# Up product of an MLP as seven block products, its weights through four shared high-part places

## The chip, the cores and the metric

One Trainium2 chip, one core. The metric is device time in microseconds of one execution of the whole kernel, as the median of several runs.

## The reference

One encoder layer and a final norm, applied to two requests with shared weights: 512 and 256 tokens, so 768 rows of width 1024. All data are 32-bit floats. Attention and gates come first; the change concerns the rest of the layer:

```python
    x = x + mixed @ w_out
    h = rmsnorm(x, g_mlp)
    u = jnp.square(jax.nn.relu(h @ w_up))
    return x + u @ w_down
```

with w_up of 1024 x 4096 and w_down of 4096 x 1024, then a last rmsnorm.

## The kernel before, in words

**Split products.** Every large product is made of three matmuls per pair of operands. ACT copies an operand to a rounded type (its high part), DVE or POOL subtracts that from the operand (its low part), and TensorE adds high x high, high x low and low x high in PSUM. So each operand needs a "cut": one ACT copy and one subtraction with two SBUF inputs.

**The MLP** is worked off in eight steps of 512 columns of w_up (`MLP_STEPS`, L42; from L1131 on PE, with a loop of its own on each engine). The 768 tokens are two halves of 384 (`HALF`). A step has two halves of work:

- *Up* (L1017): for token half h and column chunk c, in the order of `UP_LATER` (L60; `UP_FIRST` in step 0), eight chunks k of the contraction, three matmuls each with 384 columns, into one of two `score_ps` banks. ACT takes the relu out of the bank (L1187), DVE multiplies relu and bank into a square (`square_up`, L1550) and stores it in `u_raw`.
- *Down* (L1032): the product of u (two token halves x two column halves) with a 512 x 1024 block of w_down is made with seven block products in place of eight. Operands are blocks A11 to A22 of u and sums S1 to S4 of them, and blocks B11 to B22 of w_down and sums T1 to T4 (`PRODUCTS`, L64). A unit is one product for one of three token rows r: six matmuls with 512 columns. `DOWN_ORDER` (L71) takes rows 0 and 1 together through all seven products, then row 2. Each unit ends in a PSUM bank (X, Y or Z, two of each) and DVE adds it into x2 (`add_down`, L1613); a later unit in the same bank waits for that add.

**Preparing operands.** SP loads the step's w_up rows as eight chunks of 256 KB into slots of a 16-slot ring and w_down as eight more (L776 to L802). ACT makes high parts (`cut_up` L1153, `cut_b` L1159, `cut_u` L1168) and POOL low parts (L815 to L856): eight ring chunks of 512, seven w_down blocks of 1024, four u blocks of 768 elements per partition. DVE makes the T sums (`sum_b` L1557), the S sums of u (`sum_u` L1577), and the low parts of S1 to S3 (`cut_u` L1596). The seven high parts of w_down and u each have a place of their own.

**What sets the order.** There is no planner at run time: each engine runs its own instruction list in order and waits on counting semaphores, so a wait holds up all that stands behind it on that engine. Up to the MLP the lists come from one list of steps made in `make_schedule` (L155 to L368): the last output products wo0 and wo1, six units each, with `norm2` (second rmsnorm of a tile), `turn2` (transposing a normed tile, four blocks at a time), `hi_up` (high part of a w_up chunk) and `up` between them. From step 0's down product on, each engine has a hand-written order.

**The end.** As rows of x2 are finished (`FINISHED`, `OUTPUT_AT`, L80 to L82), ACT and DVE make the last norm tile by tile and SP writes it out; the last tile is done in two halves.

## Time and profile before

| what | value |
|---|---|
| median of 3 runs (lowest to highest) | 1113.26 us (1112.84 to 1113.77) |
| profiled execution, first to last instruction (span) | 1110.7 us |
| mean granted TensorE clock in it | 0.999 of full speed |
| busy: PE, DVE, ACT, POOL | 1091.0, 617.8, 443.8, 449.0 us |
| first matmul of the MLP, last matmul of the kernel start at | 602.65 and 1102.92 us |
| MLP step (between first up matmuls of steps 2 and 3) | 62.31 us |

The profile shows one execution of this kernel; the runs are timed around the whole execution, so the median is 2.6 us above the span. Times in views are counted from the span's start. PE is TensorE's matmuls, DVE VectorE, ACT ScalarE, POOL GpSimd, SP the engine that issues most transfers. A matmul's own duration overlaps with the next one, so spacing of starts is what it costs.

### The profile page before, as it was taken

Reading aid. Unit: us, or ns where it says so; the run is one execution under the profiler, and the core shown is the slowest. Engines: PE = TensorE matmul, PEld = TensorE weight load, DVE = VectorE, ACT = ScalarE, POOL = GpSimd, SP = SyncE. Lnnn points to the kernel's source line nnn. Section 1 sums busy time; section 2 is a strip of 40 time slices with the busy share of each in tenths; the row PEclk is TensorE's granted clock in tenths of the full one; section 3 lists DMA queues with packets and bytes.
Section 4 is the critical chain, followed back from the end, with each engine's and each line's share of the span. In section 5 each row is a group of like instructions: output and inputs, shape, how many; then the busy total and the mean of one; then the engine's idle time right before and its main releaser. Section 6 shows DMA issues by size and latency. Waiting matters only on the chain.

```text
span 1110.7 us, 16639 instructions
## 1 busy us (share of the span) xinstructions
PE 1091.0 (98%) x6138; PEld 973.7 (88%) x6138; DVE 617.8 (56%) x1042; ACT 443.8 (40%) x873; POOL 449.0 (40%) x270
## 2 busy tenths in 40 slices
PE   7999999999999999999999999999999999999997
PEld 6877788888889999999788989899998989898995
DVE  6456544545553345124425866757575756657577
ACT  6626555555655312133225523334241424334323
POOL 4412011020112314143722757557373747557360
PEclk9999999999999999999999999999999999999999
DMA  9520110202020302032422031222222031222202
GB/s 302 180 62 15 30 48 1 78 1 77 1 72 8 101 16 95 1 96 76 189 76 75 2 104 50 76 76 76 76 74 77 1 111 40 77 74 76 76 0 113
DMA packets 46325, 77.09 MB, mean 69 GB/s; under 512 B 6721, under 2 KB 17345, under 8 KB 46273
## 3 DMA queue, kind: packets, MB, share of 16 engines
q1 hardware_dynamic: 43904, 72.09, 19.7%
q10 hardware_dynamic: 2368, 4.30, 1.0%
q8 instruction: 34, 0.56, 0.2%
q14 instruction: 19, 0.15, 0.0%
HBM read 73.17 MB, written 3.19 MB: 69 GB/s over the span
## 4 chain that ended last, share of the span: by engine, by line
PE 95%; DVE 3%; ACT 1%; issue 1%; DMA 0%; SPq 0%; DVEq 0%; ACTq 0%
PE unit_ps L867 13%; PE unit_ps L868 12%; PE unit_ps L869 12%; PE score_ps L869 8%; PE score_ps L868 8%; PE score_ps L867 8%; PE out_ps L1011 3%; PE unit_ps L1054 3%; PE unit_ps L1052 3%; PE unit_ps L1053 3%; PE turn_ps L987 3%; PE turn_ps L1052 2%; PE turn_ps L1053 2%; PE turn_ps L1054 2%; PE out_ps L1054 2%; PE out_ps L1052 2%
## 5 line engine op out<-in xcount | busy, mean ns | idle before, releaser
L816 POOL TENSOR_TENSOR ring_lo<-ring_whole,ring_hi 128x512 fp32r<-128x512 f32 x172 | 226.1, 1345 | 400.6 <-ACT ring_hi L1151 400.6
L867 PE MATMUL score_ps<-act_hi,ring_hi 128*128 128x384 f32 x512 | 171.3, 335 | 0.0
L868 PE MATMUL score_ps<-act_lo,ring_hi 128*128 128x384 f32 x512 | 171.1, 334 | 0.0
L869 PE MATMUL score_ps<-act_hi,ring_lo 128*128 128x384 f32 x512 | 171.1, 334 | 0.0
L867 PE MATMUL unit_ps<-ring_hi,act_hi 128*128 128x512 f32 x336 | 144.0, 428 | 1.4 <-DVE act_lo L1856 1.4
L868 PE MATMUL unit_ps<-ring_lo,act_hi 128*128 128x512 f32 x336 | 132.1, 393 | 0.0
L869 PE MATMUL unit_ps<-ring_hi,act_lo 128*128 128x512 f32 x336 | 132.0, 393 | 0.0
L835 POOL TENSOR_TENSOR ring_lo<-ring_whole,ring_hi 128x1024 fp32r<-128x1024 f32 x32 | 79.0, 2479 | 120.1 <-DVE tx_raw L1564 120.1
L1151 ACT ACTIVATE ring_hi<-ring_whole 128x512 fp32r<-128x512 f32 x172 | 103.1, 626 | 30.3 <-DMA ring_whole<-in_w_in 11.9
L867 PEld LDWEIGHTS score_ps<-act_hi,ring_hi 128*128 128x128 f32 x512 | 96.1, 188 | 0.3
L868 PEld LDWEIGHTS score_ps<-act_lo,ring_hi 128*128 128x128 f32 x512 | 96.1, 188 | 0.3
L869 PEld LDWEIGHTS score_ps<-act_hi,ring_lo 128*128 128x128 f32 x512 | 96.1, 188 | 0.0
L842 POOL TENSOR_TENSOR u_lo<-u_raw,u_hi 128x768 fp32r<-128x768 f32 x32 | 66.5, 2091 | 58.0 <-ACT u_hi L1174 58.0
L867 PEld LDWEIGHTS unit_ps<-ring_hi,act_hi 128*128 128x128 f32 x336 | 75.2, 224 | 16.6 <-issue 7.0
L867 PE MATMUL unit_ps<-act_hi,ring_hi 128*128 128x384 f32 x256 | 87.0, 340 | 0.2 <-DVE mix_part L1785 0.2
L869 PE MATMUL unit_ps<-act_hi,ring_lo 128*128 128x384 f32 x256 | 85.6, 335 | 0.0
L868 PE MATMUL unit_ps<-act_lo,ring_hi 128*128 128x384 f32 x256 | 85.6, 334 | 0.0
L869 PEld LDWEIGHTS unit_ps<-ring_hi,act_lo 128*128 128x128 f32 x336 | 75.2, 224 | 9.6
L1619 DVE TENSOR_TENSOR x<-x,unit_ps 128x512 f32<-128x512 f32 x96 | 63.7, 685 | 35.7 <-PE unit_ps L1054 34.5
L868 PEld LDWEIGHTS unit_ps<-ring_lo,act_hi 128*128 128x128 f32 x336 | 76.1, 226 | 7.8
L1554 DVE SCALAR_TENSOR_TENSOR u_raw<-score_ps,relu 128x384 f32<-128x384 f32 x64 | 35.4, 553 | 76.5 <-ACT relu L1187 76.5
L835 POOL TENSOR_TENSOR tx_lo<-tx_raw,tx_hi 128x1024 fp32r<-128x1024 f32 x24 | 66.6, 2774 | 25.3 <-DVE tx_raw L1568 14.9
(244 smaller groups left out, 2151.2 us busy)
## 6 DMA issues: line engine op xcount, KB each, us to landing
ring_whole<-in_w_up SPq DMA_DIRECT2D x64, 256.0 KB, 4.4
ring_whole<-in_w_down SPq DMA_DIRECT2D x64, 256.0 KB, 2.9
ring_whole<-in_w_in SPq DMA_DIRECT2D x48, 256.0 KB, 4.5
ring_whole<-in_w_in SPq DMA_DIRECT2D x64, 128.0 KB, 2.8
ring_whole<-in_w_out SPq DMA_DIRECT2D x16, 256.0 KB, 3.8
xT<-in_x_turned SPq DMA_DIRECT2D x16, 192.0 KB, 4.0
x_in<-in_x_prompt SPq DMA_DIRECT2D x4, 512.0 KB, 8.0
ring_whole<-in_w_a_out SPq DMA_DIRECT2D x16, 128.0 KB, 3.0
```

What stands on the lines that cost most here:

```text
L816: pool.tensor_tensor(ring_lo[:, slot, :], ring_whole[:, slot, :], ring_hi[:, slot, :].bitcast(F32), ALU.subtract).then_inc(lo_cut, 1)
L835: pool.tensor_tensor(operand(name, ring_lo, tx_lo), operand(name, ring_whole, tx_raw), operand(name, ring_hi, tx_hi).bitcast(F32), ALU.sub ...
L842: pool.tensor_tensor(u_lo[:, at], u_raw[:, at], u_hi[:, at].bitcast(F32), ALU.subtract).then_inc(u_ready_pool, 1)
L867: pe.matmul(out, sta[0], mov[0], start=first, stop=False)
L868: pe.matmul(out, sta[0], mov[1], start=False, stop=False)
L869: return pe.matmul(out, sta[1], mov[0], start=False, stop=last)
L1052: pe.matmul(out, u[0], hi[:, q, :], start=start and q == 0, stop=False, skip_group_check=True)
L1053: pe.matmul(out, u[0], lo[:, q, :], start=False, stop=False, skip_group_check=True)
L1054: last = pe.matmul(out, u[1], hi[:, q, :], start=False, stop=q == 1, skip_group_check=True)
L1151: act.activation(ring_hi[:, slot, :], ring_whole[:, slot, :], ACT.Copy).then_inc(hi_cut, 1)
L1554: dve.scalar_tensor_tensor(u_raw[:, BLOCK_AT[h, c // 2], c % 2, :], score_ps[v % 2][:, 0:HALF], 0.0, relu[:, v % 2, :], ALU.max, ALU.mult) ...
L1619: dve.tensor_tensor(part, part, bank_of[which][r % 2][:, :], ALU.add if plus else ALU.subtract)\
```

## The change

The up product gets the same treatment as the down product. In a step, w_up's 1024 x 512 block is cut in four blocks A11 to A22 (256 columns by 512 rows each), the normed and transposed tokens h in four blocks B11 to B22 (512 rows by 384 tokens); both get sums S1 to S4 and T1 to T4, and seven products of two column chunks x four chunks of the contraction take the place of eight column and token blocks x eight chunks. The token blocks and their sums are made and cut once; the weight blocks in every step.

- The results of the seven products are combined in PSUM (banks A and C collect several) and outside: ACT copies a partial sum out of PSUM (`keep`, six of 384 per step), DVE adds another bank to it (`add_up`, six). Relu and square are then both made by ACT in SBUF (`square`), where DVE made the square.
- All 14 weight operands of a step (seven for up, seven for down) have one operand of 1024 elements per partition. Their high parts pass through four places (`W_HI_SLOT`); ACT may refill a place only when the product that last used it is done. A low part replaces its raw block. The high parts of u blocks share four places too, and U_S4 shares its place with the low part of U_A11.
- SP loads eight blocks of 512 KB, each when the product that last read its place is done. The S sums of w_up for step i + 1 are made by DVE in step i's down half.
- The down product runs product by product over three rows for the first five products; the last two alternate, row by row (`DOWN_ORDER`). All results are added.
- Before the MLP: the w_up blocks are loaded when `mixed` is done, g_mlp after wo0, g_final at the end of the last up half; the weight sums of step 0 stand behind the fourth wo0 unit on DVE; the transposes of tile 3 stand inside the last wo1 unit, those of tiles 4 and 5 around the first two up products, and DVE and ACT make the token sums there.

The core of the diff (added lines with a little context; helpers that only wait on one semaphore, and the placement of the buffers, are left out):

```diff
--- before.py
+++ after.py
+U_A11, U_S1, U_S2, U_S3, U_A22, U_A12, U_S4 = range(7)
+U_LO_AT = [U_S4, U_S1, U_S2, U_S3, U_A22, U_A12, U_S4]
+U_HI_SLOTS = 4
+U_LO_POOL, U_LO_DVE = [U_A11, U_A22, U_A12, U_S4], [U_S1, U_S2, U_S3]
+PIECES = [(U_A11, 0), (U_A11, 1), (U_A22, 0), (U_A22, 1), (U_S1, 0), (U_S1, 1), (U_A12, 0), (U_A12, 1)]
+UP = [("A11", "B11", "A", True), ("A12", "B21", "E", True), ("S2", "T2", "A", False), ("S1", "T1", "C", True),
+      ("S3", "T3", "A", False), ("S4", "B22", "C", False), ("A22", "T4", "A", False)]
+DOWN = [("B11", "X", True), ("T1", "Y", True), ("T2", "X", False), ("T3", "X", False), ("T4", "X", False),
+        ("B21", "Z", True), ("B22", "Y", False)]
+ADDS = [(0, 0), (1, 1), (0, 1), (1, 1), (1, 0), (0, 0), (0, 1)]
+DOWN_ORDER = [(r, n) for n in range(5) for r in range(3)] + [(r, n) for r in range(3) for n in (5, 6)]
+UP_COUNT, DOWN_COUNT = 2 * len(UP), len(DOWN_ORDER)
+W_HI_SLOT = [0, 1, 2, 3, 0, 1, 2, 3, 0, 1, 2, 0, 1, 2]
...
+        if i == 3:
+            steps.append(("sum_up",))
+    steps.append(("load_gain",))
     for i in range(TILES):
+        if i == 5:
+            steps += [("part", "wo1", 5, 0, 4), ("turn2", 3, 0), ("turn2", 3, 1)]
         unit("wo1", i, TILES)
+        steps.append(("norm2", i))
         if i < 4:
+            steps += [("hi_up", i), ("norm2_late", i)]
+        if i == 4:
+            steps.append(("norm2_late", i))
         if 2 <= i < 5:
             steps += [("turn2", i - 2, 0), ("turn2", i - 2, 1)]
+    steps += [("turn2", 4, 0), ("norm2_late", 5), ("turn2", 4, 1), ("up", 0), ("turn2", 5, 0), ("turn2", 5, 1), ("up", 1)]
...
+        w_hi = [placed(RING_AT + j * BLOCK, f"w_hi{j}", [P, 1024], F32R) for j in range(4)]
...
+        up_bank = {"A": score_ps, "E": out_ps, "C": unit_ps}
+        down_bank = {"X": [out_ps[0], out_ps[1], turn_ps[0]], "Y": [turn_ps[1], unit_ps[0], unit_ps[1]],
+                     "Z": [score_ps[0], score_ps[1], score_ps[0]]}
...
+            sp.wait_ge(mixed_done, 16)
+            for name in ("A21", "A22", "A11", "A12"):
+                load_w(0, name)
             sp.wait_ge(unit_done, N_UNITS)
             for name in ("B11", "B12", "B22", "B21"):
+                load_w(0, name)
             with sp.Fori(1, MLP_STEPS) as i:
+                for name in ("A11", "A12", "A21", "A22"):
+                    sp.wait_ge(up_done, i * UP_COUNT + (2 * (W_HOMES.index(name) + 1) - UP_COUNT))
...
+            def cut_w(i, m):
+                home = W_HOMES[m]
+                pool.wait_ge(w_cut, i * W_COUNT + m + 1)
+                if m in (0, 1):
+                    wait_summed(pool, i, ("S3", "S4")[m])
+                elif m in (7, 8, 9):
+                    wait_summed(pool, i, ("T1", "T2", "T4")[m - 7])
+                pool.tensor_tensor(w_lo[home][:, :], w_raw[home][:, :], w_hi[W_HI_SLOT[m]][:, :].bitcast(F32),
+                                   ALU.subtract).then_inc(w_ready, 1)
...
+            def half_step(i):
+                for m in (6, 7, 8, 9, 10):
+                    cut_w(i, m)
+                cut_u(i, U_A22)
+                cut_u(i, U_A12)
+                cut_w(i, 11)
+                cut_u(i, U_S4)
+                cut_w(i, 12)
+                cut_w(i, 13)
+            for m in range(4):
+                cut_w(0, m)
+            cut_t("T2", 1, slice(0, 2 * P), 7)
+            cut_t("T2", 3, slice(2 * P, HALF), 11)
+            cut_t("T1", 2, slice(0, 2 * P), 11)
+            cut_t("T1", 4, slice(2 * P, HALF), 11)
+            cut_w(0, 4)
+            cut_w(0, 5)
+            cut_t("T4", 7, slice(0, HALF), 11)
+            cut_u(0, U_A11)
+            half_step(0)
+            with pool.Fori(1, MLP_STEPS) as i:
+                cut_w(i, 0)
+                cut_w(i, 1)
+                cut_w(i, 2)
+                cut_w(i, 3)
+                cut_u(i, U_A11)
+                cut_w(i, 4)
+                cut_w(i, 5)
+                half_step(i)
...
+            def up(i, n, first=False):
+                w, b, which, start = UP[n]
+                home, hi = W_HOMES[n], W_HI_SLOT[n]
+                pe.wait_ge(w_ready, i * W_COUNT + n + 1)
+                for c in range(2):
+                    if n == 0 and c == 0 and not first:
+                        pe.wait_ge(added, i * DOWN_COUNT + (down_at(2, 5) - DOWN_COUNT))
+                    if n == 3 and c == 0 and not first:
+                        pe.wait_ge(added, i * DOWN_COUNT)
+                    if n in (2, 4):
+                        pe.wait_ge(up_kept, i * 6 + (n - 2 + c + 1))
+                    if n == 5:
+                        pe.wait_ge(up_added, i * 6 + (2 + c + 1))
...
+                    last.then_inc(up_done, 1)
+            def down(i, r, n, first=False):
...
+                    pe.wait_ge(w_ready, i * W_COUNT + (7 + n + 1))
+                    if n in U_LO_POOL:
+                        pe.wait_ge(u_ready_pool, i * 4 + (U_LO_POOL.index(n) + 1))
                     else:
+                        pe.wait_ge(u_ready_dve, i * 3 + (U_LO_DVE.index(n) + 1))
+                if n == 0 and r == 2 and first:
+                    for half in range(2):
+                        pe.wait_ge(*free_of(turn_free, plan.turn_no[("turn2", TILES - 1, half)]))
+                if n == 1 and r > 0:
+                    pe.wait_ge(up_added, i * 6 + (4 + r))
+                if n in (2, 3, 4):
+                    pe.wait_ge(added, i * DOWN_COUNT + down_at(r, n - 1 if n > 2 else 0))
+                if n == 5 and r == 0:
+                    pe.wait_ge(relu_done, i * 8 + 8)
+                if n == 5 and r == 2:
+                    pe.wait_ge(added, i * DOWN_COUNT + down_at(0, 5))
+                if n == 6:
+                    pe.wait_ge(added, i * DOWN_COUNT + down_at(r, 1))
+                out = down_bank[which][r][:, :]
...
+            def cut_next(i, m):
+                slot = W_HI_SLOT[m]
+                wait_used(act, i, max(j for j in range(W_COUNT) if W_HI_SLOT[j] == slot))
+                cut_w(i + 1, m)
+            def cut_own(i, m):
+                slot = W_HI_SLOT[m]
+                wait_used(act, i, max(j for j in range(m) if W_HI_SLOT[j] == slot))
+                cut_w(i, m)
+            def cut_u(i, at):
+                act.wait_ge(u_squared, i * 8 + {U_A11: 2, U_A22: 4, U_A12: 8}.get(at, 6))
+                if at in (U_S1, U_S2, U_S3, U_S4):
+                    act.wait_ge(u_summed, i * 6 + {U_S1: 4, U_S2: 5, U_S3: 5, U_S4: 6}[at])
+                if at >= U_HI_SLOTS:
+                    act.wait_ge(down_done, i * DOWN_COUNT + down_end(at - U_HI_SLOTS))
+                act.activation(u_hi[at % U_HI_SLOTS][:, :, :], u_raw[at][:, :, :], ACT.Copy).then_inc(u_cut, 1)
+            def keep(i, n, c):
+                act.wait_ge(up_done, i * UP_COUNT + (2 * n + c + 1))
+                if n == 2:
+                    act.wait_ge(up_added, i * 6 + c + 1)
+                into = u_raw[U_A22][:, c, :] if n == 3 else kept[c][:, :]
+                act.activation(into, up_bank[UP[n][2]][c][:, 0:HALF], ACT.Copy).then_inc(up_kept, 1)
...
+            def up_half(i):
+                keep(i, 0, 0)
+                keep(i, 0, 1)
+                square(i, 0)
+                square(i, 1)
+                cut_own(i, 4)
+                keep(i, 2, 0)
+                keep(i, 2, 1)
+                cut_u(i, U_A11)
+                cut_own(i, 5)
+                keep(i, 3, 0)
+                keep(i, 3, 1)
+                cut_own(i, 6)
+                square(i, 2)
+                square(i, 3)
+                cut_own(i, 7)
+                square(i, 4)
+                cut_own(i, 8)
+                square(i, 5)
+                square(i, 6)
+                cut_u(i, U_S1)
+                square(i, 7)
+                cut_u(i, U_S2)
+                cut_u(i, U_S3)
+            def down_half(i):
+                cut_own(i, 9)
+                cut_own(i, 10)
+                cut_u(i, U_A22)
+                cut_own(i, 11)
+                cut_u(i, U_A12)
+                cut_own(i, 12)
+                cut_u(i, U_S4)
+                cut_own(i, 13)
...
+            cut_t("T2", slice(0, 2 * P), 6)
+            cut_t("T1", slice(0, 2 * P), 5)
+            cut_t("T2", slice(2 * P, HALF), 10)
+            cut_t("T1", slice(2 * P, HALF), 9)
+            cut_t("T3", slice(0, HALF), 12)
+            cut_t("B22", slice(0, HALF), 0)
+            cut_t("T4", slice(0, HALF), 11)
+            up_half(0)
+            down_half(0)
+            with act.Fori(1, MLP_STEPS) as i:
+                cut_next(i - 1, 0)
+                cut_next(i - 1, 1)
+                cut_next(i - 1, 2)
+                cut_next(i - 1, 3)
+                up_half(i)
+                down_half(i)
...
+            def add_up(i, v):
+                at, c = PIECES[v]
+                a, e, b = (up_bank[x][c][:, 0:HALF] for x in "AEC")
+                into = u_raw[at][:, c, :]
+                dve.wait_ge(up_done, i * UP_COUNT + (2 * (1, 4, 5)[v // 2] + c + 1))
+                dve.wait_ge(up_kept, i * 6 + ({U_A11: 0, U_A22: 4, U_S1: 2}[at] + c + 1))
+                if at == U_A22:
+                    dve.tensor_tensor(into, a, into, ALU.add).then_inc(up_added, 1)
                 else:
+                    dve.tensor_tensor(into, e if at == U_A11 else b, kept[c][:, :], ALU.add).then_inc(up_added, 1)
...
+                    out = dve.tensor_tensor(u_raw[U_S2][:, :, :], u_raw[U_A22][:, :, :], u_raw[U_S3][:, :, :], ALU.subtract)
+                else:
+                    dve.wait_ge(u_squared, i * 8 + 8)
+                    dve.wait_ge(u_summed, i * 6 + 5)
+                    dve.wait_ge(down_done, i * DOWN_COUNT + down_end(0))
+                    out = dve.tensor_tensor(u_raw[U_S4][:, :, :], u_raw[U_A12][:, :, :], u_raw[U_S2][:, :, :], ALU.subtract)
                 out.then_inc(u_summed, 1)
             def cut_u(i, at):
...
+            def up_half(i, first=False):
+                add_up(i, 0)
+                add_up(i, 1)
+                if first:
+                    cut_t("T3", 5)
+                    cut_t("B22", 6)
+                for name in ("T1", "T2", "T3", "T4"):
+                    sum_w(i, name)
+                for v in range(2, 5):
+                    add_up(i, v)
+                add_up(i, 5)
+                for n in range(5):
+                    sum_u(i, n)
+                cut_u(i, U_S1)
+            def down_half(i, more=True):
+                add_down(i, 0, 0)
+                add_down(i, 1, 0)
+                sum_u(i, 5)
+                cut_u(i, U_S2)
+                add_down(i, 2, 0)
+                cut_u(i, U_S3)
+                add_down(i, 0, 1)
+                add_down(i, 1, 1)
+                if more:
+                    sum_w(i + 1, "S1")
+                    sum_w(i + 1, "S2")
+                add_down(i, 2, 1)
+                for r in range(3):
+                    add_down(i, r, 2)
+                if more:
+                    sum_w(i + 1, "S3")
+                for r in range(3):
+                    add_down(i, r, 3)
+                if more:
+                    sum_w(i + 1, "S4")
+                for r in range(3):
+                    add_down(i, r, 4)
```

## Rows read from the trace of the kernel before

**Rows 1.** The page's head and its first part: busy time, share, instructions by engine.
```profile
span 1110.7 us, 16639 instructions
PE 1091.0 (98%) x6138; PEld 973.7 (88%) x6138; DVE 617.8 (56%) x1042; ACT 443.8 (40%) x873; POOL 449.0 (40%) x270
```
**Rows 2.** The page's fourth part: the chain that ended last, by engine.
```profile
PE 95%; DVE 3%; ACT 1%; issue 1%; DMA 0%; SPq 0%; DVEq 0%; ACTq 0%
```
**Rows 3.** Stretches: length; PE, PEld, DVE, ACT, POOL busy (x); clock; DMA share; GB/s.
```profile
729.27:791.58 62.31, 62.31 (x319) 56.95 (x318) 39.79 (x49) 21.20 (x30) 36.63 (x19) 1.00 0.20 67
729.27:762.56 33.29, 33.29 (x193) 33.29 (x192) 22.42 (x24) 13.03 (x18) 22.94 (x9) 1.00 0.10 35
762.56:791.58 29.02, 29.02 (x127) 23.66 (x127) 17.37 (x26) 8.17 (x12) 13.69 (x10) 1.00 0.31 105
```
**Rows 4.** PE's timeline: first up matmuls of steps 0, 2 and 3 (start, duration).
```profile
602.65 0.42 PE L867 MATMUL score_ps<-act_hi,ring_hi 128*128 128x384 f32 x1
...
729.27 0.34 PE L867 MATMUL score_ps<-act_hi,ring_hi 128*128 128x384 f32 x1
...
791.58 0.34 PE L867 MATMUL score_ps<-act_hi,ring_hi 128*128 128x384 f32 x1
```
**Rows 5.** POOL's cuts by line: least, median, greatest duration in ns.
```profile
L835 POOL TENSOR_TENSOR tx_lo<-tx_raw,tx_hi x24: 2400/2711/3322, 614.5 to 1056.7; 128x1024 fp32r<-128x1024 f32 x24
L842 POOL TENSOR_TENSOR u_lo<-u_raw,u_hi x32: 1841/1986/2620, 631.6 to 1078.3; 128x768 fp32r<-128x768 f32 x32
```
**Rows 6.** DVE's sums, cut and adds by line, columns as in rows 5.
```profile
L1564 DVE TENSOR_TENSOR tx_raw<-ring_whole x8: 1224/1224/1226, 609.6 to 1041.9; 128x1024 f32<-128x1024 f32 x8
L1592 DVE TENSOR_TENSOR u_raw<-u_raw x32: 544/551/2201, 632.0 to 1068.9; 128x384 f32<-128x384 f32 x32
L1600 DVE TENSOR_TENSOR u_lo<-u_raw,u_hi x24: 945/958/2645, 637.0 to 1074.0; 128x768 fp32r<-128x768 f32 x24
L1619 DVE TENSOR_TENSOR x<-x,unit_ps x96: 679/686/690, 642.3 to 1101.8; 128x512 f32<-128x512 f32 x96
```
**Rows 7.** ACT's high parts and relus by line, columns as in rows 5.
```profile
L1165 ACT ACTIVATE ring_hi<-ring_whole x32: 1042/1058/1065, 608.5 to 1054.2; 128x1024 fp32r<-128x1024 f32 x32
L1174 ACT ACTIVATE u_hi<-u_raw x56: 827/834/849, 622.7 to 1076.2; 128x768 fp32r<-128x768 f32 x56
L1187 ACT ACTIVATE relu<-score_ps x64: 467/491/495, 607.1 to 1074.3; 128x384 f32<-128x384 f32 x64
```
**Rows 8.** DMA issues: the slowest of 512 KB (count, KB each, median us to landing).
```profile
gain_fin<-in_g_final ACTq DMA_DIRECT2D x1, 512.0 KB, 11.0
```
**Rows 9.** DVE's timeline in the up half of step 2.
```profile
734.64 1.22 DVE L1568 TENSOR_TENSOR tx_raw<-ring_whole,tx_raw 128x1024 f32<-128x1024 f32 x1
735.77 1.22 DVE L1570 TENSOR_TENSOR ring_whole<-ring_whole 128x1024 f32<-128x1024 f32 x1
...
743.37 2.24 DVE L1582 TENSOR_TENSOR u_raw<-u_raw 128x384 f32<-128x384 f32 x1
```
**Rows 10.** POOL's timeline in the same stretch (in brackets: idle before, and what ended it).
```profile
735.94 3.31 POOL L835 TENSOR_TENSOR tx_lo<-tx_raw,tx_hi 128x1024 fp32r<-128x1024 f32 x1 [1.92 <-DVE tx_raw L1568]
...
742.78 2.42 POOL L835 TENSOR_TENSOR ring_lo<-ring_whole,ring_hi 128x1024 fp32r<-128x1024 f32 x1
745.14 2.73 POOL L835 TENSOR_TENSOR tx_lo<-tx_raw,tx_hi 128x1024 fp32r<-128x1024 f32 x1
```
**Rows 11.** DVE's timeline at the start of the MLP: tile 5's normed row.
```profile
605.24 1.29 DVE L1438 SCALAR_TENSOR_TENSOR xn<-x,rms,gain_mlp 128x1024 f32<-128x1024 f32 x1
```
**Rows 12.** The end's timeline: PE's last matmul.
```profile
1102.92 0.40 PE L1054 MATMUL turn_ps<-ring_hi,u_lo 128*128 128x512 f32 x1
```
**Rows 13.** PE's timeline at the start of the kernel (two matmuls a row).
```profile
5.66 1.22 PE L926 MATMUL turn_ps<-ring_hi,act_hi 128*128 128x512 f32 x2 [5.66 <-ACT ring_hi L1151]
...
8.39 1.02 PE L926 MATMUL turn_ps<-ring_hi,act_lo 128*128 128x512 f32 x2
9.24 0.63 PE L926 MATMUL score_ps<-ring_hi,act_lo 128*128 128x512 f32 x2
```

More of the change, by code:

```diff
@@ L82 @@
[L82 to L99 removed]
+RING_SHIFT = 4
+U_A11, U_S1, U_S2, U_S3, U_A22, U_A12, U_S4 = range(7)
+U_LO_AT = [U_S4, U_S1, U_S2, U_S3, U_A22, U_A12, U_S4]
```

612 lines of the change are left out of this document (296 added, 316 removed).

## The prediction, made before the changed kernel was run

> **What bounds the kernel now.** First the page's busy times: TensorE is busy for 98% of a span of 1110.7 us, no other engine over 56% [rows 1]. The chain that ended last agrees: 95% of it is PE [rows 2]. Then one steady MLP step, cut from one first up matmul to the next (729.27 to 791.58): PE is busy 62.31 of 62.31 us at clock 1.00, 33.29 in the up half and 29.02 in the down half, while DVE has 39.8, POOL 36.6 and ACT 21.2 us of work [rows 3, 4]. So a step costs its matmuls, 33.29/192 = 0.1734 us for one of 384 columns and 29.02/126 = 0.2303 us for one of 512, and everything else is hidden. The change takes matmuls away and adds to what is hidden; the question is whether the cover holds.
>
> **What is removed.** The up product goes from 8 x 8 x 3 = 192 matmuls to 7 x 2 x 4 x 3 = 168. 24 x 0.1734 = 4.16 us a step, 33.3 us in eight steps. The down product keeps its 126. With no wait anywhere a step would be 58.15 us and the kernel 1113.3 - 33.3 = 1080 us.
>
> **What is added, by engine, per step.** POOL cuts 14 blocks of 1024 elements and 4 of 768: 14 x 2.40 + 4 x 1.84 = 41.0 us undisturbed [rows 5]; before, its 36.6 us included being held up. DVE operations that read two SBUF tensors: 8 block sums at 1.22 (four are new), 5 of 768 at 0.95, 4 of 384 at 0.55, together 16.7 us [rows 6]; beside them 21 adds of 0.69 and 6 of about 0.56 that read PSUM, so 34.6 us in all. ACT: 14 x 1.06 + 7 x 0.83 + 22 (six kept sums, eight relus, eight squares) x 0.49 = 31.4 us [rows 7]. No engine is full, so busy shares alone would say "hidden". SP issues eight loads of 512 KB instead of sixteen of 256 KB, each behind the product that last read its place. The tightest is A22, free when the up half ends and read 11.4 us later (below); the slowest landing of 512 KB in the trace is 11.0 us [rows 8]. I cost the loads at nothing; without that cover a late microsecond goes straight into the chain below.
>
> **The row that decides.** Two DVE sums start at 734.64 and 735.77, 1.13 apart; the POOL cut issued at 735.94 lasts 3.31 us instead of 2.40, so it began when the second sum was done. The DVE sum at 743.37 lasts 2.24 instead of 0.55: it ends 0.41 after the POOL cut that began at 742.78 and lasted 2.42, and the next POOL cut, at 745.14, lasts 2.73 [rows 9, 10]. Adds out of PSUM never exceed 0.69 [rows 6]. So a DVE operation on two SBUF tensors and a POOL cut run one at a time, in turns. In such a row a POOL cut takes 2.36 (742.78 to 745.14), one of 768 scaled down 1.82, a DVE sum 1.10, one of 768 about 0.85, the tenth of a microsecond by which neighbours overlap taken off.
>
> **The schedule of a step**, t = 0 at its first up matmul; a product takes 24 x 0.1734 = 4.16.
>
> Up half. POOL's order is weights 0 to 3, then the low part of U_A11, then weight 4. ACT makes U_A11's high part behind keep(2, 1), which waits for the third product: 12.5 + 0.1 + 0.4 + 0.83 = 13.9. POOL then needs 1.84 + 2.40, so weight 4 is ready at 18.2, where PE wants it at 16.6: a wait of 1.6. Nothing covers it. The other weights come 2 us or more ahead. The half ends at 29.15 + 1.6 = 30.75.
>
> Down half. PE's first block (three rows, 4.15) ends at 34.9. DVE may write U_S4 only then, since that place held the low part of U_A11; ACT, queued behind the last squares, gives T2's high part at about 36. From 35.0 on DVE and POOL alternate without a gap: sum U_S4 0.85, cut U_S2 0.85, T2 2.36, cut U_S3 0.85, T3 2.36, sum S1 1.1, U_A22 1.82, sum S2 1.1, U_A12 1.82, T4 2.36, sum S3 1.1, U_S4 1.82, B21 2.36, sum S4 1.1, B22 2.4. DVE's seven are 6.95, POOL's eight 17.3, together 24.2: B22 is ready at 59.3. PE waits twice on this row. The fourth block needs the add of (0, 2), which stands on DVE behind sums S1 and S2 of the next step: 47.8 instead of 43.3. The unit (0, 6) needs B22: 59.35. The first wait is covered by the second. Five units of 1.38 remain: 59.35 + 6.9 = 66.2 us a step, against 62.3.
>
> Both ends for the unseen case of a long row of such turns: if POOL's cuts ran back to back with the sums beside them, 17.3 instead of 24.2 and a step of about 60.4; at the median of the held-up forms (2.71, 1.99) and full 1.22 and 0.96, it is 13.5 + 6.0 + 7.8 = 27.3 and a step of 69.3 [rows 5, 6]. I take 66.2: the rows nearest to it are turns of exactly these two kinds.
>
> The first step. Tile 5's normed row is written at 605.24 + 1.29 = 606.5 [rows 11]; the transposes and DVE's sums and ACT's copies per tile come after it, and I put the last ACT copy at 612.9 (seven DVE operations at 0.69 and a copy of 0.6, the transposes between). ACT then has seven T and B22 cuts of 7680 elements in all ahead of keep(0, 0): 7.2 us at 1.06 per 1024 less overlap. The third product waits for that keep: 620.6. Five products 20.8 and half a microsecond for weight 6: the down half begins at 641.9, 39.25 us after the old start at 602.65 [rows 4]. With one more microsecond for POOL's backlog, step 0 is p + 9.5, where p is the period (39.25 - 30.75 + 1.0). The last step has no sums for a next one: p - 4.4. The earlier loads of A blocks, the gain moved behind wo0 and SP's final gain, issued 36 us before use, lie beside matmuls: nothing.
>
> **The sum.** Start 602.65; eight steps 8p + 9.5 - 4.4; tail: now 1110.7 - 1103.15 = 7.55 from the last matmul (1102.92 + 0.23 [rows 12]) to the end, plus 0.8 as the last adds stand behind an output of 1.29; and 1113.26 - 1110.7 = 2.55 outside the span. That is 618.7 + 8p; at 66.2, 1148 us, 3.1% slower. The profiled execution agrees with the median but for those 2.55.
>
> **Rivals.**
> Cover holds in the down half (faster): POOL's cuts fill only their own waits and DVE's sums cost them nothing. p = 60.4, no gain in the last step: 618.7 + 4.4 + 8 x 60.4 = 1106. It decides below p = 61.8, that is if the 24.2 us row is 4.4 us shorter. For: POOL is idle for 25.7 us of a step now [rows 3]. Against: rows 9 and 10, and that ACT hands out high parts late, so POOL cannot start before 36.
> Everything hidden: 1080. It also needs weight 4 ahead of U_A11's cut, against POOL's order as written.
> The clock falls in the pauses (slower still). At the start of the kernel two matmuls of 512 columns take 0.85 us until 9.24, with PE running since 5.66 [rows 13], against 0.46 in the MLP: 3.6 us at 1.2 GHz, then 2.4. If the pause from 43.3 to 47.8 brings the lower level back for as long, the fourth block ends 1.7 later, which the 1.4 us that PE waits for B22 anyway nearly cover: 0.3 a step. If it lasts through blocks four and five, they end at 63.3 instead of 56.5, p = 72 and 1195 us. The Trainium skill (TensorE: Matmul & The Clock Gate, "HAM oscillation — how this bites in real kernels") says that long enough waits between bursts of matmuls make every burst begin cold; by that rule each step pays such a start. No pause inside the MLP stands in the trace of before to test it.
>
> **Numbers.** Turns of DVE and POOL set the step (p 62.5 to 69.5): 0.80. Clock lost through the blocks: 0.05. Down half covered: 0.11, of which 0.04 so close to break-even that it counts as no change. All hidden: 0.04. So faster 0.11, within 0.2% (2.2 us, about what a measurement of this kernel can tell) 0.04, slower 0.85. Range: p = 62.5 gives 1119, p = 69.3 gives 1173; I take 1118 to 1172, leaving out the two faster cases and the lost clock.
>
> **What would show it.** Right: PE's busy share falls to about 92%; in a step PE waits before the fifth up product on POOL (1.6), before the fourth down block on DVE's add (4.5) and before a unit near the end on POOL (1 to 2); block sums on DVE last 2 to 3 us where a cut runs; POOL has no gap between 36 and 59 us of a step; the first step's third product waits 6 us on ACT. Wrong: DVE sums at 1.22 beside running cuts, steps under 61.8, or PE without a wait in the down half. A granted clock under 1.00 in the down half would speak for the third rival.

## The result and the profile after

The changed kernel takes 1159.69 us (median of four runs, 1158.78 to 1161.29), the one before 1113.25 beside it: a ratio of 1.0416, 95% interval 1.0401 to 1.0431, so 4.2% slower. Forecast were 1148 us and 3.1%, in a range of 1118 to 1172. Two executions, one of e5 below (5942 us) and one of the kernel before (3121 us), took several times as long as the rest and are left out of the ratios.

The head of the page of the changed kernel, its busy times and the chain that ended last, against [rows 1, 2]:

```profile
span 1159.5 us, 16420 instructions
PE 1085.9 (94%) x5946; PEld 954.0 (82%) x5946; DVE 642.5 (55%) x1016; ACT 523.9 (45%) x984; POOL 532.5 (46%) x267
...
PE 68%; issue 12%; DVE 9%; POOL 7%; ACT 3%; POOLq 0%; DMA 0%; DVEq 0%; SPq 0%; ACTq 0%
```

PE has 192 matmuls fewer, but its busy share fell from 98 to 94% and its share of the chain from 95 to 68%. Its busy time fell by 5.1 us, where 33.3 us of matmuls were taken away: the mean granted clock is 0.981 instead of 0.999, which by estimate is (0.999 - 0.981) x 1159.5 = 21 us of longer matmuls. No other engine is over 55%: shares still say "hidden", the chain does not. What PE waited for (total us, times, longest):

```profile
PE out_ps L1150 <- DVE x L1787: 27.0, 7, 5.5
PE score_ps L1114 <- POOL lo_A L891: 11.8, 8, 1.8
PE score_ps L1114 <- ACT kept L1289: 6.1, 1, 6.1
...
PE out_ps L1150 <- POOL lo_T L891: 2.3, 8, 0.6
```

L1150 is the first matmul of a down unit, L1787 DVE's add, L1114 the first matmul of an up product. A whole later step, and the same cut at the first down matmul (columns as in [rows 3]):

```profile
955.76:1022.16 66.40, 59.88 (x296) 52.79 (x294) 42.52 (x44) 30.21 (x43) 45.80 (x18) 1.00 0.20 63
...
955.76:987.00 31.24, 29.80 (x170) 29.48 (x169) 12.07 (x13) 17.58 (x28) 21.08 (x9) 1.00 0.27 84
987.00:1022.16 35.16, 30.08 (x128) 23.30 (x126) 30.45 (x32) 12.63 (x15) 24.72 (x9) 1.00 0.14 45
```

The step has 6.5 us in which PE is idle, where the old step had none. POOL's 45.8 and DVE's 42.5 busy us hold time in which each stands still for the other. The row of turns in that down half: first DVE's part (block sums S1, S2, then adds; S3, S4), then POOL's.

```profile
993.66 2.56 DVE L1773 TENSOR_TENSOR u_lo<-u_raw,u_hi 128x768 fp32r<-128x768 f32 x1
...
997.35 2.23 DVE L1712 TENSOR_TENSOR raw_S<-raw_A 128x1024 f32<-128x1024 f32 x1
999.61 2.72 DVE L1716 TENSOR_TENSOR raw_S<-raw_S,raw_A 128x1024 f32<-128x1024 f32 x1
1002.26 0.67 DVE L1787 TENSOR_TENSOR x<-x,unit_ps 128x512 f32<-128x512 f32 x1
1002.86 1.27 DVE L1787 TENSOR_TENSOR x<-x,out_ps 128x512 f32<-128x512 f32 x2
...
1004.65 2.79 DVE L1718 TENSOR_TENSOR raw_A<-raw_A 128x1024 f32<-128x1024 f32 x1
...
1009.16 3.44 DVE L1722 TENSOR_TENSOR raw_S<-raw_A,raw_S 128x1024 f32<-128x1024 f32 x1
```

```profile
992.49 2.92 POOL L891 TENSOR_TENSOR lo_T<-raw_T,w_hi 128x1024 fp32r<-128x1024 f32 x1 [5.81 <-ACT w_hi L1260]
995.38 3.12 POOL L891 TENSOR_TENSOR lo_B<-raw_B,w_hi 128x1024 fp32r<-128x1024 f32 x1
998.46 5.56 POOL L906 TENSOR_TENSOR u_lo<-u_raw,u_hi 128x768 fp32r<-128x768 f32 x2
1003.97 2.40 POOL L891 TENSOR_TENSOR lo_T<-raw_T,w_hi 128x1024 fp32r<-128x1024 f32 x1
1006.32 2.84 POOL L906 TENSOR_TENSOR u_lo<-u_raw,u_hi 128x768 fp32r<-128x768 f32 x1
1009.11 5.75 POOL L891 TENSOR_TENSOR lo_B<-raw_B,w_hi 128x1024 fp32r<-128x1024 f32 x2
```

From 992.49 to 1014.86 POOL has no gap. A block sum is 1.22 alone [rows 6] and 2.2 to 3.4 here; the adds between them stay at 0.67, but the three that PE's fourth block needs stand behind S1 and S2 and run from 1002.86 on. PE's two longer pauses of that half (duration, then idle time before in brackets):

```profile
1003.59 0.50 PE L1150 MATMUL out_ps<-w_hi,u_hi 128*128 128x512 f32 x1 [3.59 <-DVE x L1787]
1015.08 0.50 PE L1150 MATMUL turn_ps<-w_hi,u_hi 128*128 128x512 f32 x1 [1.14 <-DVE x L1787]
```

The second ends 0.2 us after B22's cut did (1009.11 + 5.75 = 1014.86); the add that the profile names is not what unit (0, 6) needs.

### The profile page after: what moved, and what is told of

It reads as the page before. It is cut to its first block, busy times and chain, and to the rows that moved or that the text cites. A ratio compares the mean times of both kernels' runs of the same rounds, so it can differ in the third digit from the quotient of the medians.

```text
span 1159.5 us, 16420 instructions
## 1 busy us (share of the span) xinstructions
PE 1085.9 (94%) x5946; PEld 954.0 (82%) x5946; DVE 642.5 (55%) x1016; ACT 523.9 (45%) x984; POOL 532.5 (46%) x267
## 4 chain that ended last, share of the span: by engine, by line
PE 68%; issue 12%; DVE 9%; POOL 7%; ACT 3%; POOLq 0%; DMA 0%; DVEq 0%; SPq 0%; ACTq 0%
PE unit_ps L946 12%; PE unit_ps L948 11%; PE unit_ps L947 11%; POOL lo_S L891 3%; PE out_ps L1090 3%; POOL lo_A L891 3%; PE turn_ps L1066 3%; DVE x L1787 2%; PE out_ps L1150 2%; PE score_ps L1114 2%; PE out_ps L1151 2%; PE out_ps L1152 2%; PE score_ps L1117 2%; PE score_ps L1116 2%; PE score_ps L1027 1%
## 5 line engine op out<-in xcount | busy, mean ns | idle before, releaser
L868 POOL TENSOR_TENSOR ring_lo<-ring_whole,ring_hi 128x512 fp32r<-128x512 f32 x108 | 141.6, 1334 | 367.3 <-ACT ring_hi L1251 367.3
L891 POOL TENSOR_TENSOR lo_A<-raw_A,w_hi 128x1024 fp32r<-128x1024 f32 x32 | 78.2, 2444 | 71.0 <-ACT w_hi L1260 70.9
L891 POOL TENSOR_TENSOR lo_B<-raw_B,w_hi 128x1024 fp32r<-128x1024 f32 x32 | 89.8, 2813 | 21.3 <-ACT w_hi L1260 21.2
L891 POOL TENSOR_TENSOR lo_T<-raw_T,w_hi 128x1024 fp32r<-128x1024 f32 x24 | 65.4, 2726 | 45.9 <-ACT w_hi L1260 45.9
L1150 PE MATMUL out_ps<-w_hi,u_hi 128*128 128x512 f32 x128 | 57.0, 446 | 29.6 <-DVE x L1787 27.0
L1114 PE MATMUL score_ps<-a_hi_T,w_hi 128*128 128x384 f32 x192 | 66.7, 347 | 18.0 <-POOL lo_A L891 11.8
L1251 ACT ACTIVATE ring_hi<-ring_whole 128x512 fp32r<-128x512 f32 x108 | 63.7, 623 | 20.0 <-DMA ring_whole<-in_w_in 11.9
L1260 ACT ACTIVATE w_hi<-raw_B 128x1024 fp32r<-128x1024 f32 x32 | 33.6, 1051 | 81.4 <-PE turn_ps L1152 81.4
L1116 PE MATMUL score_ps<-a_lo_T,w_hi 128*128 128x384 f32 x192 | 66.1, 344 | 0.0
L1260 ACT ACTIVATE w_hi<-raw_A 128x1024 fp32r<-128x1024 f32 x32 | 33.7, 1053 | 65.7 <-PE score_ps L1152 42.9
```

The costliest lines, as they stand in the source:

```text
L868: pool.tensor_tensor(ring_lo[:, slot, :], ring_whole[:, slot, :], ring_hi[:, slot, :].bitcast(F32), ALU.subtract).then_inc(lo_cut, 1)
L891: pool.tensor_tensor(w_lo[home][:, :], w_raw[home][:, :], w_hi[W_HI_SLOT[m]][:, :].bitcast(F32), ALU.subtract).then_inc(w_ready, 1)
L1114: pe.matmul(out, whi[:, k, cols], a_hi[b][:, k, :], start=start and k == 0, stop=False, skip_group_check=True)
L1116: pe.matmul(out, whi[:, k, cols], a_lo[b][:, k, :], start=False, stop=False, skip_group_check=True)
L1150: pe.matmul(out, uhi, whi[:, q, :], start=start and q == 0, stop=False, skip_group_check=True)
L1251: act.activation(ring_hi[:, slot, :], ring_whole[:, slot, :], ACT.Copy).then_inc(hi_cut, 1)
```

## The experiments

Each run is the changed kernel with one edit, unless it says more, timed beside the kernel before on the same chip. "First" is the time from the first step's first up product to the second step's, "later" the same for the six steps behind it, from PE's timeline of the profiled execution. The edits are shown shortened: statements are joined by semicolons, dots stand for what is left out, and waits that an edit brings with it are not shown.

| run | total, us | ratio to before (95%) | first | later steps |
|---|---|---|---|---|
| changed kernel | 1159.7 | 1.042 (1.040 to 1.043) | 80.9 | 66.4 or 67.1, mean 66.63 |
| e1 POOL's order | 1148.9 | 1.032 (1.030 to 1.034) | 81.0 | 64.69 |
| e2 adds ahead of S1, S2 | 1174.6 | 1.055 (1.053 to 1.057) | 83.6 | 68.25 |
| e3 short cuts of B21, B22 | 1158.4 | 1.040 (1.038 to 1.042) | 82.4 | 66.1 or 67.1 |
| e4 e2 and e3 | 1172.0 | 1.052 (1.050 to 1.054) | 82.6 | 68.4 |
| e5 all sums last | 1136.7 | 1.021 (1.019 to 1.023) | 75.0 | 63.35 |
| e6 as e5, U cuts on DVE | 1155.0 | 1.039 (1.037 to 1.041) | 81.7 | 64.74 |
| e10 as e6, adds first | 1132.6 | 1.016 (1.014 to 1.018) | 78.5 | 62.64 |
| e7 first step | 1164.2 | 1.046 (1.044 to 1.048) | 86.4 | 66.5 |
| e11 first step, again | 1155.8 | 1.038 (1.036 to 1.039) | 75.0 | 66.6 |
| e8 all parts | 1135.1 | 1.020 (1.018 to 1.021) | 80.6 | 61.7, then 63.2 |
| e9 all parts, again | 1105.6 | 0.993 (0.992 to 0.995) | 72.8 | 59.23 |
| e12 as e9, U cuts on POOL | 1108.2 | 0.995 (0.994 to 0.997) | 71.9 | 59.0 to 59.9 |

**e1, POOL's order in the loop.**

```
                 cut_w(i, 3)
-                cut_u(i, U_A11)
                 cut_w(i, 4)
+                cut_u(i, U_A11)
                 cut_w(i, 5)
```

> POOL's order in the loop becomes weight 4, low part of U_A11, weight 5 (before: U_A11, weight 4, weight 5). Turns theory: the pause of 1.43 us ahead of the fifth up product goes in the seven later steps, the down half and its row of turns start that much earlier, and nothing behind gives it back: 7 x 1.43 = 10 us, so about 1150 against 1159.7. Rival, that a step lasts as long as all the turns of POOL and DVE together, wherever the pauses stand: the pause moves to another place and the time stays at 1158 to 1161.

1148.9: 10.8 us less, as the theory said. A later step lost 1.9 us, 0.5 more than PE's idle time of 1.43; by the spacing of starts (972.43 to 974.21 instead of 0.18) that pause cost 1.6. Total turns are the same, so "all turns of a step" is not what bounds it; where PE has to wait is.

**e2 and e4, adds ahead of S1 and S2; e3, short cuts.**

```
-                if more: sum_w(i + 1, "S1"); sum_w(i + 1, "S2")
                 add_down(i, 2, 1)
                 for r in range(3): add_down(i, r, 2)
-                if more: sum_w(i + 1, "S3")
+                if more: sum_w(i + 1, "S1"); sum_w(i + 1, "S2"); sum_w(i + 1, "S3")
```

```
+                cols = slice(0, 256 if m >= 12 else 1024)
-                pool.tensor_tensor(w_lo[home][:, :], ...
+                pool.tensor_tensor(w_lo[home][:, cols], ...
```

> DVE's adds of (2, 1) and of the three rows of the third block go ahead of the block sums S1 and S2, which then run right before S3. Turns theory: the pause of 3.6 us ahead of the fourth down block goes, but T4's low part still comes out of the same row at about 50.6 us of a step and B22's at 59.1, so PE waits about 3.3 us ahead of the fifth block instead and then for B22; the period stays at 66.4, the total at 1156 to 1160. Rival, that the adds standing behind the sums are what costs: 3.6 us in each of seven steps, about 25 us, so 1134.

> The low parts of B21 and B22 are subtracted by POOL in 256 of 1024 columns; the rest of each low part is set to zero by ACT, so that part of the computation is left out. The row of turns then ends 3.5 us earlier. Turns theory with two pauses that cover each other: the pause ahead of the fourth block is untouched and PE is busy from there to the end of the step but for up to 1.1 us, so 0 to 1.1 us a step, 1153 to 1160 in all, near 1158. Rival, that the end of the row (B22) alone sets the period: 3.5 x 7 = 24, so 1135.

> The adds ahead of the sums and the short cuts of B21 and B22 in one kernel (the same part of the computation left out). Turns theory: with the row's end 3.5 us earlier the pause for T4 ahead of the fifth block is the last one left, PE then runs on to the end of the step, the period falls to 63.2 to 64.0 and the total by 18 to 22 us to 1138 to 1142, though neither edit alone brings more than a few. Rival, that both edits act by themselves: the sum of what the two single runs gained.

e3 came out where it was expected, at 1158.4: a row that ends earlier brings nothing while an earlier pause keeps PE busy to the step's end (the mean of the later steps stayed at 66.63, at a clock of 0.95 to 0.97 in each). e2 missed both forecasts, at 1174.6. DVE's timeline of e2 shows why:

```profile
1009.07 2.56 DVE L1712 TENSOR_TENSOR raw_S<-raw_A 128x1024 f32<-128x1024 f32 x1
1011.67 3.28 DVE L1716 TENSOR_TENSOR raw_S<-raw_S,raw_A 128x1024 f32<-128x1024 f32 x1
1014.87 2.81 DVE L1718 TENSOR_TENSOR raw_A<-raw_A 128x1024 f32<-128x1024 f32 x1
1017.61 1.27 DVE L1787 TENSOR_TENSOR x<-x,out_ps 128x512 f32<-128x512 f32 x2
```

PE, at the start of the fifth block:

```profile
1018.34 0.80 PE L1150 MATMUL out_ps<-w_hi,u_hi 128*128 128x512 f32 x1 [5.83 <-DVE x L1787]
```

Three sums in a row, 8.6 us with the cuts that they take turns with, and behind them the adds that the fifth block needs. What I had followed was T4's low part, ready at 1013.87 (10.49 + 3.38 past 1000); PE began the fifth block at 1018.34, after 5.83 us, behind those adds: the wait had moved to the next item of the same queue. e4 (1172.0) then missed its forecast too, and came near its rival, the sum of what e2 and e3 changed alone (1159.7 + 14.9 - 1.3 = 1173.3): the pause ahead of the fifth block (5.8 us in its later steps too) comes from DVE's queue, not from the row's end. So the price of a stretched sum falls on whatever stands behind it on DVE.

**e5, all four sums behind the fifth block's adds.**

```
+                add_down(i, 2, 1)
+                for n in (2, 3, 4):
+                    for r in range(3): add_down(i, r, n)
+                if more:
+                    for name in ("S1", "S2", "S3", "S4"): sum_w(i + 1, name)
```

> The run with the adds ahead of S1 and S2 alone came out at 1174.6, not 1156 to 1160: PE's pause moved to the fifth down block and grew to 6.8 us, since S1, S2 and S3 then stood together ahead of the adds of the fourth block on DVE. Here all four block sums of the next step stand behind the adds of the fifth block. Turns theory: no add waits behind a sum, T4's low part is ready at 48.5 us of a step, B22's at 56.2 (three of the sums now fall behind it), the period is about 63 and the total 1130 to 1142. Rival, that only the order of DVE's queue costs and POOL's cuts are not held up: both pauses of the down half go, the period is 59.8 and the total about 1112.

1136.7 and a period of 63.35: the turns theory's 63, not the rival's 59.8. POOL's row in one of its steps is the reason; here it ends at 991.55, 55.2 us behind the step's start at 936.37, instead of 59.1:

```profile
973.10 2.90 POOL L891 TENSOR_TENSOR lo_T<-raw_T,w_hi 128x1024 fp32r<-128x1024 f32 x1 [5.81 <-ACT w_hi L1260]
...
986.80 4.75 POOL L891 TENSOR_TENSOR lo_B<-raw_B,w_hi 128x1024 fp32r<-128x1024 f32 x2
```

Those two last cuts took 5.75 beside a sum and take 4.75 without one.

**e6 and e10, three U cuts on DVE instead of POOL.**

```
-U_LO_POOL, U_LO_DVE = [U_A11, U_A22, U_A12, U_S4], [U_S1, U_S2, U_S3]
+U_LO_POOL, U_LO_DVE = [U_A11], [U_S1, U_S2, U_S3, U_A22, U_A12, U_S4]
```

> As the run before, and DVE also does the cuts of U_A22, U_A12 and U_S4 that POOL did. A cut of 768 is 0.85 of DVE's time against 1.82 of POOL's. Turns theory: what counts is the sum of both engines' time in the row, which becomes 2.9 us shorter, so that B22 is ready at 51.3, ahead of need; the period falls to 59.9 to 60.5 and the total to 1112 to 1122. Rival, that DVE's queue is what costs: three more instructions stand ahead of DVE's adds, so no faster than the run before, rather 1 to 3 us a step slower.

> The run in which DVE cuts U_A22, U_A12 and U_S4 took 1155 us, 18 more than without that, as the rival said: the cuts stood ahead of the adds of the third block on DVE, each held up to 2.5 us by a POOL cut, and the fourth block waited 3.1 us. Here the same cuts stand behind those adds (U_A22 ahead of the add of (0, 3), U_A12 behind it, U_S4 behind the adds of the fourth block). Turns theory, with an add's price being the turns of what stands ahead of it: the pause goes, B22 is ready at 51 to 52 us of a step, the period is 59.8 to 61 and the total 1112 to 1121, under the 1136.7 of the sums moved alone. Rival, that DVE's longer queue only moves the pause again: 1137 or more.

e6 took 1155.0, 18 us more than e5 (1.4 a later step, 6.7 in the first): its rival was right. DVE's timeline (two cuts, then the adds that the fourth block needs):

```profile
989.32 1.97 DVE L1772 TENSOR_TENSOR u_lo<-u_raw,u_hi 128x768 fp32r<-128x768 f32 x1
991.22 0.68 DVE L1786 TENSOR_TENSOR x<-x,unit_ps 128x512 f32<-128x512 f32 x1
991.81 2.52 DVE L1772 TENSOR_TENSOR u_lo<-u_raw,u_hi 128x768 fp32r<-128x768 f32 x1
994.26 1.27 DVE L1786 TENSOR_TENSOR x<-x,out_ps 128x512 f32<-128x512 f32 x2
```

A cut that costs DVE 0.95 alone cost the adds behind it 2.0 and 2.5. With the adds first (e10) the pause ahead of the fourth block was gone and the total 1132.6: faster than e5, so the shorter row does count, but by 0.7 us a step where 2.4 to 3.5 were expected. Left in a step are 1.4 us for weight 4 (e1's) and 1.4 for an add of the last units, which stands behind the four sums.

**e7 and e11, the first step.** On ACT the first product's copies go ahead of three high parts; DVE cuts T2. e11 also leaves only T1's sum ahead of the third and fourth product's adds, and puts weight 6 ahead of U_A11 on POOL.

```
-            cut_t("T3", ...); cut_t("B22", ...); cut_t("T4", ...)
+            keep(0, 0, 0); keep(0, 0, 1)
+            cut_t("T3", ...); cut_own(0, 4); cut_t("B22", ...); cut_own(0, 5); cut_t("T4", ...)
```

```
+                if first:
+                    sum_w(i, "T1"); add_up(i, 2); add_up(i, 3)
+                    sum_w(i, "T2"); sum_w(i, "T3"); add_up(i, 4); add_up(i, 5); sum_w(i, "T4")
```

> Only the first step is changed: ACT keeps the first product (two copies of 384) ahead of the high parts of T3, B22 and T4, and DVE, idle there, cuts T2 in place of POOL. The third product then waits for T2's low part until about 619.8 instead of 624.7. Theory that the order on ACT cost those 6 us: the first step gets 4 to 7 us shorter (at half clock behind the pause until now), 1152.5 to 1156 in all. Rival, that POOL's backlog in the first step sets its end whatever starts it: 1158.5 to 1160.5.

> The first step alone again, as in the kernel with all parts, and everything else as in the changed kernel: ACT keeps the first product ahead of T3, B22 and T4, DVE cuts T2, only T1's sum stays ahead of the third and fourth product's adds, weight 6 goes ahead of U_A11 on POOL. The first try moved the pause to the sixth product (9.6 us) and took 1164.2. Theory that the first step's excess is the order of single-file queues: third product from 619.8, no pause of 9.6, down half from about 642, one pause of some 4 us for U_S1's low part, then the row of turns as in the other steps: step 1 begins near 681 instead of 688.7, so 1150 to 1155 in all. Rival, that the first step has more cuts and sums than it can hold (backlog of turns): 1158 or more.

e7's third product began at 619.97 instead of 624.73, as expected, and yet the kernel got 4.5 us slower, which neither theory had. DVE and PE in e7:

```profile
628.29 3.43 DVE L1731 TENSOR_TENSOR raw_T<-raw_B 128x1024 f32<-128x1024 f32 x1
631.82 4.29 DVE L1735 TENSOR_TENSOR raw_T<-raw_B,raw_T 128x1024 f32<-128x1024 f32 x1
636.04 2.82 DVE L1737 TENSOR_TENSOR raw_B<-raw_B 128x1024 f32<-128x1024 f32 x1
638.78 3.35 DVE L1741 TENSOR_TENSOR raw_T<-raw_B,raw_T 128x1024 f32<-128x1024 f32 x1
642.06 1.01 DVE L1752 TENSOR_TENSOR u_raw<-score_ps,u_raw 128x384 f32<-128x384 f32 x2
```

```profile
642.75 0.66 PE L1112 MATMUL unit_ps<-a_hi_B,w_hi 128*128 128x384 f32 x1 [9.62 <-DVE u_raw L1752]
```

Four T sums, 13.9 us with their turns, ahead of an add that PE needs: the same pattern a third time. With that order mended as well (e11) the first step is 5.9 us shorter than in the changed kernel and the total 1155.8. That run lies 0.8 us over its forecast; in its profiled execution (1157.5) the first product began at 610.05 instead of 607.83, which is ahead of the edit.

**e8, e9 and e12, all parts in one kernel.** e8 joins e1, the U cuts on DVE, late sums and e7; ACT makes the high parts of B11, T1 and T2 as soon as their places are free. e9 puts DVE's adds ahead of its cuts, spreads the sums (S1 behind the fourth block's adds, S2 and S3 behind the fifth's, S4 behind the next five adds), takes e11's first step and makes T3's high part early too. e12 is e9 with the three U cuts back on POOL and S1, S2 behind the fifth block's adds.

```
                 for r in range(3): add_down(i, r, 2)
+                cut_u(i, U_A22); add_down(i, 0, 3); cut_u(i, U_A12)
+                add_down(i, 1, 3); add_down(i, 2, 3); cut_u(i, U_S4); sum_w(i + 1, "S1")
                 for r in range(3): add_down(i, r, 4)
+                sum_w(i + 1, "S2"); sum_w(i + 1, "S3")
+                for r, n in tail[:5]: add_down(i, r, n)
+                sum_w(i + 1, "S4"); add_down(i, *tail[5])
```

> All that the theory names in one kernel: POOL's order of the first experiment, DVE's cuts of U_A22, U_A12 and U_S4, S1 and S2 behind the adds of the fourth block and S3 and S4 behind those of the fifth, the first step as changed, and ACT making the high parts of B11, T1 and T2 as soon as their places are free, so that POOL fills its gaps in the up half. Turns theory: the row in the down half then has 14 to 15 us of work in place of 23.5, B22 is ready ahead of need, a step comes near its 58.15 us of matmuls (58.2 to 59.5), and the total is 1094 to 1108, below the 1113.3 of the kernel before. Rival, that the sum of POOL's and DVE's turns over a whole step is the bound: 51 us of turns plus what they wait for high parts still gives 61 or more, 1116 or more.

> All parts in one kernel once more, with what the two misses showed: adds ahead of DVE's cuts as in the run beside this one; S1 behind the adds of the fourth block, S2 and S3 behind the fifth, S4 behind the adds of the last five units; POOL's order of the first experiment; high parts on ACT as soon as their places are free (B11, T1, T2, T3); and in the first step, where the up product waited 9.6 us for an add behind four stretched block sums, only T1's sum stays ahead of the third and fourth product's adds, and weight 6 goes ahead of U_A11 on POOL. Turns theory: no pause over 1 us in a later step, period 58.2 to 59.5, the first step 15 us shorter than in the changed kernel, in all 1088 to 1104, below the 1113.3 of the kernel before. Rival, that turns move the pauses again wherever DVE's order is changed: 1113 or more.

> The kernel with all parts, but the cuts of U_A22, U_A12 and U_S4 back on POOL, and S1 and S2 behind the adds of the fifth block. The row of turns in the down half is 2.9 us longer than with DVE's cuts but starts with T2 already done and has the block sums behind it: 35.0 + 3 x 0.85 + 5 x 2.36 less T2 + 3 x 1.82 gives T4 ready at 45.1, needed at 45.8, and B22 at 52.5, needed at 51.3 to 52. Turns theory: what counted was the order, the period is 59 to 60.3 and the total 1103 to 1114. Rival, that the shorter row by DVE's cuts was needed: a pause of 2 to 3 us a step is back with the clock that it costs, 1120 or more.

e8 stood at 1135.1 for e6's and e7's reasons (2.4 us ahead of the fourth block each step, 9.6 in the first). e9 takes 1105.6: a ratio of 0.993 (0.992 to 0.995) to the kernel before, 54 us under the changed kernel with the same matmuls. Its page, and one step in two stretches, cut just ahead of its first down matmul (947.05; columns as in [rows 3]):

```profile
PE 1067.5 (97%) x5946; PEld 943.5 (86%) x5946; DVE 683.7 (62%) x1042; ACT 523.2 (47%) x984; POOL 470.6 (43%) x241
```

```profile
917.57:947.00 29.43, 29.43 (x169) 29.42 (x168) 16.40 (x14) 18.52 (x29) 24.96 (x10) 1.00 0.29 89
947.00:976.79 29.79, 29.44 (x129) 23.56 (x128) 29.35 (x35) 11.68 (x14) 12.70 (x6) 1.00 0.17 53
```

One pause of 0.35 us is left. The period is inside the forecast, the total 1.6 us over it, since the first step gave back 8 us where 15 were expected. e12, with 2.9 us more of turns in the row, is at 1108.2, nearly the same and within its forecast: the orders brought nearly all of the gain, not the engine of the three cuts. Of the 25 us by which e9 stays above the 1080 of everything hidden, about 20 lie in the later start of the first product (607.86 against 602.65) and in the first step (72.8 where 58.15 are matmuls).

## Why the prediction was right, and where it was off

**The row of turns: right in mechanism and size, but not all that sets a step.** PE's busy share is 94% where 92 was named. Forecast was a gapless row from 35 to 59.3 us of a step; in the step shown it starts with DVE's sum U_S4 at 35.6 (991.32), and B22 is ready at 59.1. The period was to be 66.2; the six steps have a mean of 66.63. The bounds were 60.4 (cuts back to back) and 69.3, and the choice between them, turns as in [rows 9, 10], was right: e5, which takes the sums behind the row and leaves DVE's and POOL's work as it is, ended the row at 55.2 instead of 59.1 (four sums of 1.1 moved) and gained 3.3 us a step. The Trainium skill ("SBUF — State Buffer", section "SBUF: two separate sides") says that a DVE instruction with two SBUF inputs and a GpSimd instruction exclude each other for the whole instruction; the stretched sums beside adds of 0.67 agree.

**The three pauses.** Weight 4: forecast 1.6, measured 1.43 idle and 1.6 by the spacing of starts. The add of (0, 2): 4.5, measured 3.57 to 3.59; the add let PE go on at 47.8 us of the step, as forecast, but PE came to it 0.9 later than the 43.3 of the forecast. (0, 6): 1.4, measured 1.14 in the step shown and none in the others. That the second covers the third was right, and e3 showed it. What the working did not say is which of the two is the root: it took the row's end as the bound, and e2, e4, e6 and e7 showed that DVE's queue is a bound of its own, whose pauses can cost more than the row's end. In five of the six steps PE did not wait for B22 at all, so there the row's end, on which 66.2 is built, was not what held PE up: the pause ahead of the fourth block and the low clock behind it (below) had cost as much by then. That the period came out within 0.4 us is in part luck: the sum left out the low clock and the slower up matmuls, and both fell for the most part into the wait for B22 that it counted.

**The rival of all cover holding** fell: the row was as long as forecast, not 4.4 us shorter. That another order can cover the same work was shown only afterwards, by e9 at 59.2.

**Matmuls.** 0.1734 was taken from [rows 3]; in e9's step 168 take 29.48 (947.05 - 917.57), so 0.1755, and the step less its pause is 58.87, not 58.15. Half of the 0.7 us is the up matmuls (168 x 0.0021 = 0.35). The down matmuls keep their 0.230, and the other half is wider spacing at three starts around short waits (0.35, 0.74 and 0.34 where 0.23 is usual; 0.35 of this is the pause). The 0.7 us is a term that the sum lacked; in a step that the row bounds only part of it shows. Why the up matmuls run 1% slower, no run tells.

**The clock.** The rival with lost clock had 0.05 through whole blocks; its short form, 0.3 us a step, was worked out and is not in the sum. Its sign came: in five of the six steps the granted clock of the down half is 0.90 to 0.95. Over whole steps it is 0.97 and 0.95, at 66.4 and 67.25 us:

```profile
688.75:756.00 67.25, 62.02 (x296) 54.93 (x294) 40.81 (x44) 30.21 (x43) 45.47 (x18) 0.95 0.20 63
756.00:822.38 66.38, 61.13 (x296) 54.01 (x294) 41.80 (x44) 30.19 (x43) 45.87 (x18) 0.97 0.20 63
```

Beside the step at 1.00 and 66.40 shown above, where PE is busy for 59.88 us, matmuls take 1.1 to 2.1 us longer in these steps (1.7 was worked out), and a step gets 0 to 0.9 us longer: the wait for B22 covers most of it, as said. The prediction read the lower level at the start of the kernel off the spacing of matmuls [rows 13]; the profile's granted clock for that stretch (5.66 to 9.24) is 1.00, so there the two do not agree, and no run tells why.

**The step that failed is the first step's term.** It was p + 9.5 from 602.65, so that the second step would begin at 678.35; it began at 688.75, 10.4 later. Of the miss of 11.4 us in the prediction's sum (1148.3) that is nearly all; the six later steps add 2.6, the last step and the tail 0.8. These 13.8 us are read from the profiled execution, which took 1161.29, 1.6 over the median, and had 1.8 us outside its span instead of 2.55; the two take back 2.4.

What failed inside the term is its start. It took the times of the old trace, 602.65 for the first up matmul and 606.5 for the end of tile 5's normed row [rows 4, 11], as if the change left them alone, although it puts the transposes of tile 3 inside the last wo1 unit. There PE waited twice for DVE; the unit's add came at 607.24, the first up matmul at 607.83, and the normed row was done at 611.02, 4.5 later than forecast. From there to ACT's cuts it took 6.0 us where 6.4 were forecast, so ACT's seven cuts started at 617.06 and not at 612.9, and the third product at 624.73 and not at 620.6. PE, DVE and ACT:

```profile
602.64 0.63 PE L1184 MATMUL turn_ps<-ident,xn 128*128 128x128 f32 x4 [1.77 <-DVE a_lo_B L1598]
603.83 0.63 PE L1184 MATMUL turn_ps<-ident,xn 128*128 128x128 f32 x4 [0.56 <-DVE a_lo_B L1598]
```

```profile
607.24 0.69 DVE L2015 TENSOR_TENSOR x<-x,unit_ps 128x512 f32<-128x512 f32 x1 [0.72 <-PE unit_ps L948]
...
609.74 1.28 DVE L1594 SCALAR_TENSOR_TENSOR xn<-x,rms,gain_mlp 128x1024 f32<-128x1024 f32 x1
```

```profile
616.56 0.60 ACT L1445 ACTIVATE a_raw_B<-turn_ps 128x512 f32<-128x512 f32 x1 [2.32 <-DVE a_raw_T L1982]
617.06 4.40 ACT L1312 ACTIVATE a_hi_T<-a_raw_T 128x1024 fp32r<-128x1024 f32 x5
...
624.11 0.86 ACT L1289 ACTIVATE kept<-score_ps 128x384 f32<-128x384 f32 x2
```

No run moves these transposes back, so this start is read from the traces and not tested. Two more items: weight 6 cost 1.82 instead of 0.5, and behind the pauses ahead of the third product and of weight 6 the clock was low, which the term left out (columns as in [rows 3]):

```profile
624.70:631.20 6.50, 6.47 (x24) 6.50 (x25) 6.50 (x5) 3.69 (x7) 3.46 (x2) 0.62 0.00 0
...
641.00:651.00 10.00, 8.18 (x39) 7.89 (x37) 7.47 (x5) 5.53 (x9) 10.00 (x5) 0.83 0.17 53
```

A mean of 0.62 is a mix of full and half clock, so the time lost is (1 - 0.62) x 6.5 + (1 - 0.83) x 10 = 4.2 us. With 4.1 for the late start and 1.3 for weight 6 that is 9.6; the down half began at 651.70 where 641.9 was forecast, 9.8 later. e11, counted from its own first product, gave back 5.9 of what lies behind the start, by order and DVE's cut of T2.

## What to carry to other kernels

Before moving work to engines with time to spare, list which of their instructions exclude each other, and then read each engine's queue for what stands behind a stretched instruction: the price is paid by the add or cut in line behind it. A pause taken away at one place can come back at the next late item of the same queue (e2, e6, e7), so follow every item behind the moved one, not only the one that was late. Here the same matmuls took 1160 or, by the order of three queues and little else (e12, where DVE also cuts the tokens' T2 in the first step), 1108 us.
